# A mixture of experts with 96 places per expert in place of 128

**Profile.** One profiled execution on the slowest core, in us unless ns is written; L12 is line 12 of the kernel. 1 busy time (PEld: TensorE's weight loads), 2 busy tenths in 40 slices (PEclk: granted clock), 3 DMA queues, 4 the chain that ended last, 5 costly groups with the idle time before them and its releaser, 6 DMA issues.

```text
span 1415.8 us, 20009 instructions
## 1 busy us (share of the span) xinstructions
PE 1393.3 (98%) x7562; PEld 1165.3 (82%) x7562; DVE 1149.6 (81%) x1153; ACT 965.2 (68%) x938; POOL 104.5 (7%) x122
## 2 busy tenths in 40 slices
PE   7999999999999999999999999999999999999998
PEld 4687899998868788888888888888888888888886
DVE  6885555555777998998898898899889889889985
ACT  5356544443775877877877787787787778777773
POOL 1743000000200500000000000000000000000110
PEclk9999999999999999999999999999999999999999
DMA  8447799543336899999999999999999999999991
GB/s 237 154 75 290 249 346 349 205 163 126 119 120 238 300 397 393 393 396 397 386 392 388 375 376 394 376 365 396 383 364 392 385 372 377 394 377 365 371 370 57
DMA packets 200900, 445.97 MB, mean 315 GB/s; under 512 B 18482, under 2 KB 27568, under 8 KB 200752
## 3 DMA queue, kind: packets, MB, share of 16 engines
q1 hardware_dynamic: 199008, 440.13, 85.4%
q0 software_dynamic: 1280, 4.20, 1.1%
q10 hardware_dynamic: 560, 0.94, 0.3%
HBM read 421.69 MB, written 21.01 MB: 313 GB/s over the span
## 4 chain that ended last, share of the span: by engine, by line
PE 90%; ACT 2%; ACTq 1%; issue 1%; DVE 0%; DVEq 0%
PE bank L442 81%; PE bank L464 3%; PE bank L721 1%; PE bank L546 1%; ACTq L1045 1%; PE bank L672 1%; PE bank L647 1%; ACT work L1441 0%; ACT w_hi L1606 0%; PE bank L929 0%; PE bank L690 0%; PE bank L950 0%; PE bank L905 0%; PE bank L470 0%; PE bank L699 0%
## 5 line engine op out<-in xcount | busy, mean ns | idle before, releaser
L2096 DVE TENSOR_TENSOR w_lo<-ring,w_hi 128x2048 fp32r<-128x2048 f32 x336 | 764.5, 2290 | 94.0 <-ACT w_hi L1606 92.6
L1606 ACT ACTIVATE w_hi<-ring 128x2048 fp32r<-128x2048 f32 x336 | 640.1, 1918 | 119.4 <-PE bank L442 117.2
L442 PE MATMUL bank<-w_hi,xg_hl 128*128 128x512 f32 x1792 | 557.0, 392 | 0.0
L442 PEld LDWEIGHTS bank<-w_hi,xg_hl 128*128 128x128 f32 x1792 | 332.8, 188 | 67.2
L442 PE MATMUL bank<-w_lo,xg_hl 128*128 128x512 f32 x896 | 349.4, 390 | 0.0
L442 PE MATMUL bank<-w_hi,at_hl 128*128 128x512 f32 x896 | 277.5, 391 | 0.0
L442 PEld LDWEIGHTS bank<-w_lo,xg_hl 128*128 128x128 f32 x896 | 168.1, 188 | 35.7
L442 PEld LDWEIGHTS bank<-w_hi,at_hl 128*128 128x128 f32 x896 | 167.0, 188 | 34.0
L442 PE MATMUL bank<-w_lo,at_hl 128*128 128x512 f32 x448 | 174.5, 390 | 0.0
L1969 DVE TENSOR_TENSOR fpart_hl<-ring,fpart_hl 128x1024 fp32r<-128x1024 f32 x66 | 80.5, 1224 | 75.1 <-ACT fpart_hl L1511 74.9
L442 PE MATMUL bank<-ht_hl,fpart_hl 128*128 128x256 f32 x1056 | 128.0, 283 | 0.0
(11 more groups left out here) (269 smaller groups left out, 1039.6 us busy)
## 6 DMA issues: line engine op xcount, KB each, us to landing
ring<-in_l_moe_w_gate SPq DMA_DIRECT2D x56, 2048.0 KB, 9.3
ring<-in_l_moe_w_up SPq DMA_DIRECT2D x56, 2048.0 KB, 9.2
ring<-in_l_moe_w_down SPq DMA_DIRECT2D x56, 2048.0 KB, 9.2
ring<-in_l_ffn_w_gate SPq DMA_DIRECT2D x5, 2048.0 KB, 13.7
ring<-in_l_ffn_w_up SPq DMA_DIRECT2D x5, 2048.0 KB, 16.6
ring<-in_l_ffn_w_down SPq DMA_DIRECT2D x5, 2048.0 KB, 15.5
buckets<-work SPq DMA_DIRECT2D x17, 512.0 KB, 16.4
results<-work SPq DMA_DIRECT2D x17, 512.0 KB, 12.6
```

Of the source, the lines that this page charges most:

```text
L442: last = mm(p, lhsT=xs[a], rhs=ws[b], start=start and q == 0, stop=stop and q == 2, **kw)
L1606: ac(w_hi(n), at(e_slot(q) * SLOT + j * HALF, HALF), ACT.Copy).then_inc(S("hi"), 1)
L2096: tt(LO[e_slot(q)][:, j * HALF:(j + 1) * HALF], at(e_slot(q) * SLOT + j * HALF, HALF), w_hi(n).bitcast(fp), ALU.subtract).then_inc(S("lo"), 1)
```

**Old kernel.**

| what | before |
|---|---|
| time, median of 3 runs | 1416.35 us (1415.23 to 1416.73) |
| profiled execution, first to last instruction | 1415.8 us |
| PE busy | 1393.3 us (98%) |
| PEld (weight loads) busy | 1165.3 us (82%) |
| DVE busy | 1149.6 us (81%) |
| ACT busy | 965.2 us (68%) |
| mean granted TensorE clock | 0.997 |
| DMA from 560 to 1360 us | 364 to 395 GB/s |

**Computes.**

```python
def moe_swiglu(h, w_router, w_gate, w_up, w_down):
    logits = (ht @ w_router).astype(jnp.float32)
    top_vals, top_idx = lax.top_k(logits, TOP_K)
    gates = jax.nn.softmax(top_vals, axis=-1)
    ...
    xs = ht[tok]
    g = lax.ragged_dot(xs, w_gate, group_sizes)
    u = lax.ragged_dot(xs, w_up, group_sizes)
    y = lax.ragged_dot(jax.nn.silu(g) * u, w_down, group_sizes)
    y = y * gates.reshape(-1)[order][:, None].astype(y.dtype)
    out = jax.ops.segment_sum(y, tok, num_segments=t)
```

**Modification.** CAP becomes 96, and with it PASSES becomes 3 and BLOCKS 25 in place of 17. The stationary blocks, the 0/1 matrix, the flips, the evictions and the buckets become 96 wide. Three blocks in place of two are zeroed after each dense weight item. The address of a token's place adds one more step for the third pass.

```diff
-CAP = 128
+CAP = 96
 PASSES = -(-T // CAP)
...
-        iota = take_c(CAP)
+        iota = take_c(P)
...
-        AT0 = hi_lo("at0_hl", C0 + 2 * KT * CAP, 2, 4, CAP)
+        AT0 = hi_lo("at0_hl", C0 + 2 * KT * P, 2, 4, CAP)
...
-            zeros_after[NAMES.index("d0") + e // 2].append(e)
+            zeros_after[NAMES.index("d0") + e // 3].append(e)
...
-                        last = transpose(p[:, a * CAP:(a + 1) * CAP], XROW[:, (4 * b + a) * P:(4 * b + a + 1) * P], CAP)
+                        last = transpose(p[:, a * CAP:(a + 1) * CAP], XROW[0:CAP, (4 * b + a) * P:(4 * b + a + 1) * P], CAP)
...
-                        sp.dma_start(buckets[e], ZROW).then_inc(S("bucket_zero"), 16)
-                        sp.dma_start(slips[e], ZROW[:, 0:4]).then_inc(S("slip_zero"), 16)
+                        sp.dma_start(buckets[e], ZROW[0:CAP]).then_inc(S("bucket_zero"), 16)
+                        sp.dma_start(slips[e], ZROW[0:CAP, 0:4]).then_inc(S("slip_zero"), 16)
...
-                        sp.dma_start(results[bass.ds(i, 1)].rearrange("e p d -> p (e d)"), YF).then_inc(S("y_stored"), 16)
+                        sp.dma_start(results[bass.ds(i, 1)].rearrange("e p d -> p (e d)"), YF[0:CAP]).then_inc(S("y_stored"), 16)
...
-                last = tsc(PICK[:, m], iota, POS[:, m, 0:1], None, ALU.is_equal)
+                last = tsc(PICK[:, m], iota[:, 0:CAP], POS[:, m, 0:1], None, ALU.is_equal)
...
             link(tsc(CMP[:, :, 0], POS0, CAP + 0.5, float((NE - 1) * CAP), ALU.is_gt, ALU.mult))
+            for n in range(2, PASSES):
+                link(tsc(CMP[:, :, 3], POS0, n * CAP + 0.5, float((NE - 1) * CAP), ALU.is_gt, ALU.mult))
+                link(tt(CMP[:, :, 0], CMP[:, :, 0], CMP[:, :, 3], ALU.add))
```

More of the change, by code:

```diff
@@ L1080, in _ @@
                     for e in zeros_after[n]:
-                        sp.dma_start(buckets[e], ZROW).then_inc(S("bucket_zero"), 16)
-                        sp.dma_start(slips[e], ZROW[:, 0:4]).then_inc(S("slip_zero"), 16)
+                        sp.dma_start(buckets[e], ZROW[0:CAP]).then_inc(S("bucket_zero"), 16)
+                        sp.dma_start(slips[e], ZROW[0:CAP, 0:4]).then_inc(S("slip_zero"), 16)
                         if e >= NE:
-                            sp.dma_start(results[e], ZROW).then_inc(S("result_zero"), 16)
+                            sp.dma_start(results[e], ZROW[0:CAP]).then_inc(S("result_zero"), 16)
                 if n == 0:
@@ L1135, in rest @@
                     if key == "main" and q == NSLOT + 5:
-                        sp.dma_start(results[bass.ds(i, 1)].rearrange("e p d -> p (e d)"), YF).then_inc(S("y_stored"), 16)
+                        sp.dma_start(results[bass.ds(i, 1)].rearrange("e p d -> p (e d)"), YF[0:CAP]).then_inc(S("y_stored"), 16)
                     if q == NSLOT + 2:
                         sp.wait_ge(S("slips"), 2 * TM * 16)
-                        sp.dma_start(META, slips[bass.ds(i, 1)].rearrange("e p d -> p (e d)")).then_inc(S("slip"), 16)
+                        sp.dma_start(META[0:CAP], slips[bass.ds(i, 1)].rearrange("e p d -> p (e d)")).then_inc(S("slip"), 16)
                         sp.wait_ge(S("bucket"), 2 * TM * 16)
-                        sp.dma_start(XROW, buckets[bass.ds(i + 1, 1)].rearrange("e p d -> p (e d)")).then_inc(S("xrow"), 16)
+                        sp.dma_start(XROW[0:CAP], buckets[bass.ds(i + 1, 1)].rearrange("e p d -> p (e d)")).then_inc(S("xrow"), 16)
             assert items[4] == ("d", 0)
@@ L1183, in _ @@
             g.iota(PIDX, pattern=[[1, 1]], base=0, channel_multiplier=1, allow_small_or_imprecise_dtypes=True).then_inc(S("pidx"), 1)
-            g.iota(iota, pattern=[[1, CAP]], base=0, channel_multiplier=0, allow_small_or_imprecise_dtypes=True).then_inc(S("iota"), 1)
+            g.iota(iota, pattern=[[1, P]], base=0, channel_multiplier=0, allow_small_or_imprecise_dtypes=True).then_inc(S("iota"), 1)
             link(g.memset(ident, 0.0))
```

**Estimate beforehand.** The prediction took TensorE to bound the expert stage, its products' some 915 us unchanged. It counted 3 us saved in the flips and 1 us in the first gather, and forecast 1411.5 us, range 1400.5 to 1416.0.

**After the run.** Change in run time: +0.68%.

The kernel with 96 places takes 1425.60 us (1423.54 to 1429.66) against 1416.54 us for the kernel before: ratio 1.0068, 95% interval 1.0053 to 1.0083. It is slower by 9.1 us.

A forecast was written before the change was run, and what follows sets the result against it.

The forecast's parts named there:

- I expect this sum to stay: Experts' compensated products on TensorE: 4032 at 0.227 us, some 915 us, claimed unchanged because the moving side keeps 512 columns.
- I give that one chance in four: Experts' products on TensorE: they start closer together with fewer stationary columns; size not given, chance one in four.
- The weight load gets shorter and lies hidden: Experts' weight loads on TensorE: from 188 ns to about 160 ns with 96 columns, already hidden under the product ahead.
- Flips: Transposes moving 128 columns on TensorE, 72 groups, 25 us: a quarter, 6 us, saved at most; 3 us counted.
- The first gather: First gather on TensorE's path, taking 5.9 us: 1 us counted as saved.
- An expert with more than 96 tokens: Strongest way to slower: flag goes up, 16 further expert turns of some 115 us, about 3250 us; 9 in 100.
- Evictions on ScalarE and VectorE bring nothing: Evictions 96 wide save time on ScalarE and VectorE, but these wait for TensorE; no gain counted.
- The added operations in the address chain run beside the first products: Address chain: two more pairs of small operations run beside the experts' first products; no cost counted.

**Why the prediction was wrong.**

The main cause: the experts' 4032 products start about 231.4 ns apart in place of 227.2, since their stationary operand is no longer a whole block of 128 columns that lies 512 bytes from the next. With blocks of 128 columns, 32 of them zeros, put back and all else of the change kept, an expert turn took 117.78 us in place of 119.64 and the kernel 1410.95 us (0.9958 of the time before). So the changed blocks cost 1.86 us a turn, 14.9 us in all. The rest of the change gives back 0.74 us a turn (118.52 to 117.78), mostly in narrower flips, 5.9 us in all. The net 1.12 us a turn (118.52 to 119.64) makes 9.0 of the 9.1 us measured.

- **"I expect this sum to stay"**, said of the products' 915 us since the moving side keeps its 512 columns. This is the step that failed, and the term that was mis-sized: put at no change, it grew by about 15 us. (4032 x 4.2 ns would be 17 us; 1.9 us come back in the 64 places right behind transposes, where the second product follows the first after 286 ns in place of 316.) More moving columns do go with a longer distance: in the kernel before, products with 256 of them start 120 ns apart (11 in the 1.48 us of the line below, the last 0.28 us long), against 227.2 with 512, both at a granted clock of 1.00. But with the same 512 moving columns the distance is 231.4 ns after the change, so they alone don't set it.

```profile
199.78 1.48 PE L442 MATMUL bank<-ht_hl,fpart_hl 128*128 128x256 f32 x11
```

- **"I give that one chance in four"**, meant for products that start closer together with fewer stationary columns. No run shows a part of the distance that shrinks with them; it went the other way, and not in proportion. With blocks 512 bytes apart a product took 227.6 ns with 128 columns loaded, 229.4 with 112, 230.0 with 96 and 230.1 with 64. With 96 columns that start 128 bytes into the block it took 231.8, with 384 bytes from block to block 231.4, and with 128 columns loaded at that same step 232.2. So there are two conditions, each of which is enough to lose the fast distance: a load short of 128 columns, and loads that start off the 512-byte step; at the step of 384 bytes the width hardly matters (231.4 and 232.2 ns).
- **The weight load gets shorter and lies hidden**: right, 188 to 162 ns, about the 160 forecast. It just isn't what sets the distance, as the 134 ns of a 64-column load go with a distance of 230 ns. Right behind transposes alone the width shows, down to 96 columns: the second product follows the first after 316 ns with 128 columns, 303 with 112, 286 with 96 and 285 with 64. The loads lie on one line (188, 175, 161 and 134 ns with 128, 112, 96 and 64 columns, 0.8 to 0.9 ns a column), while the distance rises by 1.8 ns from 128 to 112 columns and by 0.7 ns from there to 64. Why it does so, these runs don't tell.
- **Flips**, counted at 3 us of at most 6, since the loaded block keeps its 128 columns: the right sign, too small. The transposes of a group start 82 ns apart in place of 108, about the whole quarter. With whole blocks put back, and so the products at their old distance, a turn was 0.74 us shorter than before, 5.9 us in all. (Along the chain four transposes go from 0.44 to 0.33 us and eight from 0.87 to 0.66, which is 7.8 us in all; this takes in the 1.9 us right behind them.)
- **The first gather**, counted at 1 us: nothing. Its 32 products have 96 moving columns in place of 128, and still take 5.9 us (the group of PE in the profile before, then after, by form):

```profile
L929 PE MATMUL bank<-work 128*128 128x128 f32 x32 | 5.9, 373 | 0.0
L929 PE MATMUL bank<-work 128*128 128x96 f32 x32 | 5.9, 373 | 0.0
```

- **An expert with more than 96 tokens**, named as the strongest way to slower: it didn't happen, as both pages count the same 1792 products of `w_hi` and `xg_hl`, those of 8 turns. The loss came from the term that the sum held fixed.
- **Evictions on ScalarE and VectorE bring nothing**: right. The flip's eviction fell from 598 to 490 ns, and ScalarE's longest wait, that of the rounding to `w_hi` for the products, grew from 117.2 to 126.9 us.
- **The added operations in the address chain run beside the first products**: nothing else shows. With them kept and whole blocks put back, the experts' first product started at 453.80 us, against 456.79 in the kernel before.
- **The forecast of 1411.5 us**: its terms, 3 and 1 us off 1416.35, give 1412.4; the 0.9 us between have no term. With whole blocks put back the kernel's 1410.95 us lie near it by luck, as the flips gave twice what was counted and the gather nothing.

**What to carry to other kernels.**

Where float32r products with 512 moving columns follow each other behind a fresh weight load each, as here, keep the stationary operand at the full 128 columns and its blocks 512 bytes apart, even if a quarter of the columns are zeros (227.6 ns a product here, against 229.4 to 232.2 in the other forms that ran); cut the width where it is the moving side, as in the flips here (82 ns from one transpose to the next in place of 108; the gather's 32 products stayed at 5.9 us). In the expert stage, in which TensorE never waits (0.0 us idle before its products), 4.2 ns per product made some 15 us over 4032 products, while shorter evictions (490 ns in place of 598) brought nothing; so look at the distance between starts in the trace and multiply it by the count before trusting that a term stays.

**What the runs showed of the hardware.**

In these runs a product of 512 columns keeps a steady rhythm (226 or 227 ns) only with whole blocks 512 bytes apart; otherwise the distance changes from product to product, in a pattern that comes back, with a higher mean. These are distances in ns between the starts of consecutive products, worked out from the start times in the traces, a stretch of one turn each:

```
before, 128 columns, 512 bytes apart      227 226 227 227 226 227 227 226
128 put back, 512 bytes apart             227 226 227 227 226 227 227 226
112 columns, 512 bytes apart              229 231 226 229 232 226 229 232
 96 columns, 512 bytes apart              232 228 229 231 232 228 229 231
 64 columns, 512 bytes apart              234 230 236 229 224 227 234 230
 96 columns, 128 bytes into the block     230 236 228 233 230 236 228 232
after, 96 columns, 384 bytes apart        228 229 236 228 233 234 232 228
128 columns, 384 bytes apart              236 228 232 228 230 227 227 226
```

In the kernel before, the first ten or so products behind a flip show the same uneven distances (224 to 236 ns) and then fall into step; with 96 columns at the 384-byte step they never do. Away from the flips every load begins within some 4 ns of the start of the product ahead of it and ends 35 ns (128 columns) to about 90 ns (64 columns) before the next product starts, so the next product doesn't wait for the load's end as recorded. What it does wait for, these runs don't tell, nor why 96 columns that start 128 bytes into the block go with 231.8 ns and those at its start with 230.0. Whether other steps, such as 448 or 640 bytes, would do was not tried.
